# A hybrid attention and RWKV layer on eight cores: the sums over w_ada move to TensorE, and the steps in the scan one tick forward

## The chip, the cores and the metric

The kernel runs on the 8 cores of one Trainium2 chip. Each core works on its own 128 of 1024 tokens; the cores exchange nothing, so each computes what it needs of the others' tokens itself. The metric is the device time of the slowest core in microseconds (us). The profile shows one execution, on its slowest core. PE is TensorE, DVE VectorE, ACT ScalarE, POOL GpSimd and SP SyncE.

## The reference

```python
c_act = jax.nn.silu(c)
mod = einsum('bd,de->be', c_act, w_ada) + b_ada            # 1024 x 3072
shift, scale, gate = split(mod, 3)
h = rms_norm(x, g_pre) * (1.0 + scale) + shift             # (1024, 1024)
proj = h @ w_in                                            # q, k, v, gates, rwkv inputs
y_att = axial_gqa_attention(q, k, v, ...)                  # 8 query heads, 2 kv heads
r, kr, vr, wd, ad = split(centered_shift(rwkv_in, taps))
y_rwkv = bidir_rwkv7(r, kr, vr, wd, ad, ...)               # 8 heads of 64, forward and backward
#   step: S = S*w_t - (S kk_t) akk_t^T + v_t k_t^T ;  y_t = S r_t
mixed = concat(y_att * silu(g_att), y_rwkv * silu(g_rwkv))
out = x + gate * rms_norm(mixed @ w_out, g_post)
```

All is float32.

## The kernel before, in words

**Head (function `project`, up to about 93 us).** x lies transposed: 8 tiles X[:, k] of 128 channels, each 1040 columns (8 chunks of 128 tokens with one neighbour on each side). ScalarE squares the tiles, TensorE sums the squares over channels with a matrix of ones (L628), VectorE takes the reciprocal of the root (L503), and every tile is multiplied by it: tiles 4 and 6 on VectorE (L514), the others on GpSimd (L295). Meanwhile `shift` and `scale` are made from c (silu in CACT, 128 x 8) and the first 2048 columns of w_ada, 8 rows of 128 x 2048 (1 MB each) that come through a ring of five buffers. Rows 1 and 3 go through TensorE in 16 matmuls with one column each (L635); the six others are scaled and added on VectorE in two passes each (L508, L511), and TensorE sums that accumulator over partitions (L639). Small VectorE instructions (L517 to L525) make the factors AM and BM. Then VectorE computes h tile by tile (L534, and L538 for the edges), ScalarE copies its high part to HH (L343), and the low part HL is subtracted on VectorE (even tiles, L545) and on GpSimd (odd tiles, L299).

**Slots.** TensorE then projects slot after slot of 128 columns of w_in, 8 tiles times three products times 1040 columns (L659). ScalarE and GpSimd split the weights into high and low parts ahead of it (L339, L279).

**Attention and the first two pairs (function `prepare_and_attend`, up to about 382 us).** The 8 RWKV heads are 4 pairs. For each pair there are 3 steps of the class `Prepare` (i = 3 x pair + 0 to 2; 9 chunks in all: 7 of other tokens, the own one twice). A step makes decays, keys, masked products and tokens. When a pair's 3 steps are through, VectorE turns its 32x32 diagonal blocks (`blocks_turned`, L1014), GpSimd inverts them by 62 dependent pairs of instructions (`substitute`, L1036, L1038), and VectorE turns the inverses (`inverses_turned`, L1048). Pairs 0 and 1 are prepared here; the inversion of pair 1 runs at the start of the scan.

**Scan (function `scan`, about 382 to 618 us).** The order is written out by hand in 48 ticks. The 9 chunks of a pair are 5 duos; duo d begins at tick BEGIN[d] and goes through the stages 0 (products with the inverses, L1445, which wait for the pair's turned inverses), 1 to 3 (rounds: TensorE L1458, VectorE L1374), 4 (solve, L1467), 5 (state map, or for the own chunks their outputs, L1487 to L1489 on TensorE and L1390 on VectorE). After that the state is passed on chunk by chunk (L1405 to L1415 on VectorE). In each tick every engine goes through its part in order; the steps of pairs 2 and 3 (i = 6 to 11) are woven in at STEPS_AT. Each engine's queue is in order, so what stands ahead of an instruction in a tick delays it.

```python
BEGIN = [t0 + 2 * j for t0 in (0, 10, 22, 32) for j in range(NDUO)]
STEPS_AT = {7: 6, 9: 7, 13: 8, 17: 9, 19: 10, 23: 11}
FIRST_STEP, FIRST_RATES_AT = 6, 5
SUBSTITUTE_AT = {1: (0, 9), 2: (14, 21), 3: (24, 31)}
```

**End (`finish_layer`).** Group norm, gates, w_out and the residual, up to 646 us.

## Time and profile before

| | |
|---|---|
| runs, median (lowest to highest) | 649.66 us (648.72 to 651.85) |
| profiled execution, its own time | 649.83 us |
| span of the slowest core | 648.1 us (the eight: 641.8 to 648.1) |
| busy: PE, DVE | 516.1 (80%), 409.3 (63%) |
| busy: ACT, POOL | 199.7 (31%), 246.7 (38%) |
| mean granted clock of the shown core | 0.883 |

The span in 40 slices of 16.2 us; a digit is the busy share in tenths:

```profile
PE   4942679999999989689877868879897599159975
DVE  0498753548476238577577654997879955065746
POOL 0095365446544010000289338820089518810000
PEclk9855699999999999899678958898999789669979
```

PEclk is the clock granted to TensorE, 1.00 being 2.4 GHz and 0.50 the other level, 1.2 GHz. A busy PE is not one at its peak, and idle time of an engine matters only where another engine waits for it.

### The profile page before, as it was taken

The page shows a single profiled execution, that of the slowest core. Times are in us where ns is not written, and L with a number is a line of the kernel's source. Part 1 is how long each engine was busy: PE and PEld are TensorE (multiplying, and loading weights), DVE is VectorE, ACT ScalarE, POOL GpSimd, SP SyncE. Part 2 cuts the span into 40 slices and gives each one's busy share as a digit, 9 for nine tenths or more (in the row PEclk, how much of TensorE's full clock was granted, in tenths as well). Part 3 has the DMA queues.
Part 4 walks back from the last instruction along what each step waited for, and adds up shares of the span by engine and source line. Part 5 has one row for each costly group of instructions (what it writes and reads, how often), then busy time and mean ns, then how long its engine had stood idle before and what let it go on. Part 6 is the DMA issues. An engine that isn't in the chain of part 4 may idle for free. (4 is left out here: it accounts for less than half of the span.)

```text
span 648.1 us, 10119 instructions; the slowest of 8 cores (641.8 to 648.1 us)
## 1 busy us (share of the span) xinstructions
PE 516.1 (80%) x4058; PEld 432.7 (67%) x4058; DVE 409.3 (63%) x682; ACT 199.7 (31%) x419; POOL 246.7 (38%) x304
## 2 busy tenths in 40 slices
PE   4942679999999989689877868879897599159975
PEld 2642669999999978456545657768786488148832
DVE  0498753548476238577577654997879955065746
ACT  3400255333333224356314412344324232002120
POOL 0095365446544010000289338820089518810000
PEclk9855699999999999899678958898999789669979
DMA  8994111352352375210000020000000000005360
GB/s 232 332 315 135 33 47 52 85 185 97 108 169 66 123 231 189 73 50 25 1 0 1 1 74 2 26 26 25 1 3 1 0 2 3 0 1 163 100 129 33
DMA packets 15119, 50.83 MB, mean 78 GB/s; under 512 B 1504, under 2 KB 4960, under 8 KB 14048
## 3 DMA queue, kind: packets, MB, share of 16 engines
q1 hardware_dynamic: 15072, 50.18, 25.6%
q8 instruction: 32, 0.52, 0.3%
q14 instruction: 15, 0.12, 0.1%
HBM read 44.41 MB, written 5.77 MB: 77 GB/s over the span
## 5 line engine op out<-in xcount | busy, mean ns | idle before, releaser
L659 PE MATMUL PS<-HH,SPLIT 128*128 128x390 f32 x528 | 105.6, 330 | 10.6 <-DVE HL L545 8.3
L659 PEld LDWEIGHTS PS<-HH,SPLIT 128*128 128x128 f32 x528 | 87.3, 192 | 14.4 <-issue 9.2
L1038 POOL TENSOR_TENSOR XS<-XS,TMP 128x31 f32<-128x31 f32 (+15 forms) x124 | 73.2, 591 | 9.7
L1036 POOL TENSOR_TENSOR TMP<-NT,XS 128x31 f32<-128x31 f32 (+15 forms) x124 | 69.6, 561 | 9.7
L659 PE MATMUL PS<-HL,SPLIT 128*128 128x390 f32 (+1 forms) x264 | 57.5, 326 | 0.0
L1031 POOL MEMSET XS<- 128x1024 f32 x4 | 3.8, 952 | 138.3 <-DVE NT L1014 118.3
L1374 DVE TENSOR_TENSOR PLACE<-PS,RH 128x512 f32<-128x512 f32 (+1 forms) x60 | 37.2, 635 | 28.5 <-PE PS L1458 27.1
L553 DVE SCALAR_TENSOR_TENSOR X<-PS,PRM,X 128x128 f32<-128x128 f32 x72 | 19.4, 343 | 53.1 <-ACT X L355 53.1
L1458 PE MATMUL PS<-PLACE 128*128 128x128 f32 x288 | 44.9, 301 | 6.0 <-DVE PLACE L1374 6.0
L1467 PE MATMUL PS<-PLACE,INV 32*32 32x128 f32 x576 | 21.6, 288 | 31.2 <-DVE PLACE L1374 31.0
L1458 PEld LDWEIGHTS PS<-PLACE 128*128 128x128 f32 x288 | 38.5, 206 | 11.6 <-DVE PLACE L1374 8.1
L279 POOL TENSOR_TENSOR SPLIT<-WR,SPLIT 128x1024 fp32r<-128x1024 f32 x11 | 27.8, 2527 | 45.7 <-ACT SPLIT L339 45.7
L564 DVE RECIPROCAL X<-X 128x1024 f32<-128x1024 f32 (+1 forms) x6 | 36.1, 6012 | 12.6 <-ACT X L365 12.6
L659 PEld LDWEIGHTS PS<-HL,SPLIT 128*128 128x128 f32 x264 | 43.6, 191 | 0.0
L1467 PEld LDWEIGHTS PS<-PLACE,INV 32*32 32x32 f32 x576 | 15.5, 111 | 34.5 <-DVE PLACE L1374 32.6
L1337 ACT ACTIVATE PLACE<-PS 128x512 f32<-128x512 f32 (+1 forms) x20 | 11.2, 560 | 81.3 <-PE PS L1467 81.3
L698 PEld LDWEIGHTS PS<-HO,WR 128*128 128x128 f32 x256 | 29.4, 191 | 5.9 <-DMA WR<-in_w_slots 4.9
L698 PE MATMUL PS<-HO,WR 128*128 128x128 f32 (+1 forms) x256 | 30.5, 277 | 3.1 <-DMA WR<-in_w_slots 3.0
L295 POOL TENSOR_TENSOR X<-X,RSTD 128x1040 f32<-128x1040 f32 x6 | 19.8, 3337 | 33.0 <-DVE RSTD L503 33.0
L974 PE MATMUL PS<-DG,KAL 128*128 128x128 f32 x72 | 19.7, 363 | 13.4 <-DVE SB L937 10.3
L511 DVE SCALAR_TENSOR_TENSOR LEFT<-LEFT,CACT 128x1024 f32<-128x1024 f32 x10 | 26.7, 2744 | 0.0
L1048 DVE STREAM_TRANSPOSE INV<-XS 128x1024 f32<-128x1024 f32 x8 | 14.9, 1922 | 18.5 <-POOL XS L1038 18.5
(240 smaller groups left out, 1146.8 us busy)
## 6 DMA issues: line engine op xcount, KB each, us to landing
WR<-in_w_slots SPq DMA_DIRECT2D x27, 512.0 KB, 5.3
LEFT<-in_w_ada SPq DMA_DIRECT2D x8, 1024.0 KB, 17.8
keys<-X SPq DMA_DIRECT2D x8, 576.0 KB, 4.6
KR<-keys SPq DMA_DIRECT2D x12, 384.0 KB, 3.9
X<-in_xt SPq DMA_DIRECT2D x8, 520.0 KB, 10.7
RSTD<-in_w_ada SPq DMA_DIRECT2D x4, 512.0 KB, 4.3
LEFT<-in_w_ada SPq DMA_DIRECT2D x4, 512.0 KB, 4.6
CS<-in_consts SPq DMA_DIRECT2D x2, 512.0 KB, 11.9
```

Source lines behind the costliest of these rows:

```text
L279: pool.tensor_tensor(WL[:, n % 2], WR[:, n % WRING], WH[:, n % 2].bitcast(F32), ALU.subtract).then_inc(g_wl, 1)
L295: pool.tensor_tensor(X[:, k], X[:, k], RSTD[:, :], ALU.mult).then_inc(g_xn, 1)
L511: dve.scalar_tensor_tensor(out=a, in0=wt, scalar=CACT[:, k:k + 1], in1=a, op0=ALU.mult, op1=ALU.add).then_inc(d_acc, 1)
L564: dve.reciprocal(r, r).then_inc(d_rin, 1)
L659: m = pe.matmul(PS[:, slot_banks(n) + b, 0:hi - lo], w[:, n % 2, k, :], h[:, k, lo:hi], start=(k == 0 and term == 0), stop=(k == KD - 1 an ...
L698: m = pe.matmul(o, WR[:, n % WRING, k, :], h[:, k, :], start=(k == 0), stop=(k == KD - 1))
L974: pe.matmul(kappa, m["KA"][:, u, at], m["DG"][:, at], start=True, stop=True)
L1036: link(pool.tensor_tensor(t, NT[:, j + 1:32, j].unsqueeze(2).broadcast_to((P, low, left)), XS[:, j, 0:left].unsqueeze(1).broadcast_to((P, ...
L1038: step = pool.tensor_tensor(XS[:, j + 1:32, 0:left], XS[:, j + 1:32, 0:left], t, ALU.add)
L1374: dve.tensor_tensor(W[:, u, 0:n], PS[:, bank(d), 0:n], rh, ALU.add).then_inc(d_w[u], 1)
L1458: last = pe.matmul(head(PS[:, bank(d)], d, c, h), ZT[:, u, (2 * c + h) * P:(2 * c + h + 1) * P], src, start=True, stop=True)
L1467: last = pe.matmul(head(PS[q, bank(d)], d, c, h), INV[q, p % 2, 1, 2 * pos + h], head(W[q, u], d, c, h), start=True, stop=True)
```

## The change

In the head, all 8 rows of w_ada go through TensorE: the silu of c is spread over 32 columns (CB) as the stationary matrix, the row's 4 blocks of 512 columns are streamed, and each block's result goes to another group of 32 partitions of one PSUM bank, added up over the rows. ScalarE copies the bank to MODS (in HO's place), four transposes with the identity turn it into columns, and VectorE makes AM and BM. The accumulator is gone; six row buffers instead of five; w_slots[0] and the constants with the identity are loaded between rows of w_ada. All tiles of x are normalised on VectorE; odd tiles of h are computed on ScalarE, even ones on VectorE, all low parts are VectorE's. In the scan, pair 2 begins at tick 20 instead of 22 and pair 3 at 30 instead of 32, the steps stand one tick earlier, the blocks are turned at the end of the tick of a pair's last step, and the inverses in the tick ahead of the pair's begin. For that, TOK (the tokens) and SA1, SB1 (the own masked products) get a third buffer in the memory of LEFT, and are picked by pair modulo 3.

```diff
@@ -153,10 +153,12 @@
-        ADA = 5
-        WA = [LEFT[:, u * 2 * D:(u + 1) * 2 * D] for u in range(ADA)]
-        ACC = LEFT[:, ADA * 2 * D:(ADA + 1) * 2 * D]
-        SQX = [LEFT[:, (ADA + 1) * 2 * D:(ADA + 1) * 2 * D + XW], HO[:, :, :].rearrange("p a b -> p (a b)")]
+        in_left = 6
+        WA = [LEFT[:, k % in_left * 2 * D:(k % in_left + 1) * 2 * D] for k in range(KD)]
+        own_h = HO[:, :, :].rearrange("p a b -> p (a b)")
+        SQX = [LEFT[:, in_left * 2 * D:in_left * 2 * D + XW], own_h]
+        CB = LEFT[:, in_left * 2 * D + XW:][:, 0:KD * 32].rearrange("p (k n) -> p k n", k=KD)
+        MODS = own_h[:, 0:HALF]
@@ -216,14 +216,15 @@
                 for k in range(KD):
-                    if k >= ADA and k - ADA in ROWS_BY_PE:
-                        sp.wait_ge(p_ada, ROWS_BY_PE.index(k - ADA) + 1)
-                    elif k >= ADA:
-                        sp.wait_ge(d_acc, 2 * ROWS_BY_DVE.index(k - ADA) + 2)
-                    sp.dma_start(WA[k % ADA], w_ada[k * P:(k + 1) * P, 0:2 * D]).then_inc(s_ada[k % ADA], 16)
-                for n in range(WRING):
+                    if k >= in_left:
+                        sp.wait_ge(p_ada, k - in_left + 1)
+                    sp.dma_start(WA[k], w_ada[k * P:(k + 1) * P, 0:2 * D]).then_inc(s_ada[k], 16)
+                    if k == 3:
+                        sp.dma_start(WR[:, 0], w_slots[0]).then_inc(s_w[0], 16)
+                    if k == 5:
+                        sp.dma_start(CST[:, :], consts[:, 0:KEPT]).then_inc(s_ident, 16)
+                for n in range(1, WRING):
                     sp.dma_start(WR[:, n], w_slots[n]).then_inc(s_w[n], 16)
-                sp.dma_start(CST[:, :], consts[:, 0:KEPT]).then_inc(s_cst, 16)
@@ -289,14 +289,7 @@
                         pool.tensor_tensor(GSUM, GSUM, WGR[k % 2], ALU.add).then_inc(g_gate, 1)
-                pool.wait_ge(d_rs, 1)
-                for k in NORMED_BY_POOL:
-                    pool.wait_ge(s_x[k], 16)
-                    pool.tensor_tensor(X[:, k], X[:, k], RSTD[:, :], ALU.mult).then_inc(g_xn, 1)
                 low(0)
-                for k in range(1, KD, 2):
-                    pool.wait_ge(a_hh, k + 1)
-                    pool.tensor_tensor(HL[:, k], X[:, k], HH[:, k].bitcast(F32), ALU.subtract).then_inc(g_hl, 1)
@@ -337,17 +330,30 @@
                     act.activation(WH[:, n % 2], WR[:, n % WRING], ACT.Copy).then_inc(a_wh, 1)
-                high(0)
-                for k in range(KD):
+                def modulate(k):
+                    act.wait_ge(d_xn, k + 1)
+                    act.activation(X[:, k], X[:, k], ACT.Identity, scale=AM[:, k:k + 1], bias=BM[:, k:k + 1]).then_inc(a_h, 1)
+                def h_high(k):
                     act.activation(HH[:, k], X[:, k], ACT.Copy).then_inc(a_hh, 1)
+                high(0)
+                act.wait_ge(p_ada, KD)
+                act.activation(MODS, PS[:, 6, :], ACT.Copy).then_inc(a_mods, 1)
+                act.wait_ge(d_mod, 2)
+                modulate(1)
+                for k in range(0, KD, 2):
+                    h_high(k)
+                    if k + 3 < KD:
+                        modulate(k + 3)
+                    h_high(k + 1)
                     act.wait_ge(p_mm, n + 1)
-                    act.wait_ge(g_hl, KD // 2)
-                    act.wait_ge(d_hl, KD // 2)
+                    act.wait_ge(d_hl, KD)
@@ -497,52 +505,47 @@
-                for n, k in enumerate(ROWS_BY_DVE):
-                    if n == 1:
-                        dve.wait_ge(a_rs, 1)
-                        dve.reciprocal(RSTD[:, :], RSTD[:, :]).then_inc(d_rs, 1)
-                    dve.wait_ge(s_ada[k % ADA], 16 * (k // ADA + 1))
-                    for h in (0, 1):
-                        a, wt = ACC[:, h * D:(h + 1) * D], WA[k % ADA][:, h * D:(h + 1) * D]
-                        if n == 0:
-                            dve.tensor_scalar(a, wt, CACT[:, k:k + 1], None, ALU.mult).then_inc(d_acc, 1)
-                        else:
-                            dve.wait_ge(d_acc, 2 * n + h - 1)
-                            dve.scalar_tensor_tensor(out=a, in0=wt, scalar=CACT[:, k:k + 1], in1=a, op0=ALU.mult, op1=ALU.add).then_inc(d_acc, 1)
+                dve.wait_ge(a_rs, 1)
+                dve.reciprocal(RSTD[:, :], RSTD[:, :]).then_inc(d_rs, 1)
                 dve.wait_ge(d_rs, 1)
-                for k in NORMED_BY_DVE:
+                for k in range(KD):
+                    dve.wait_ge(s_x[k], 16)
                 dve.wait_ge(p_mod, 1)
-                dve.tensor_tensor(AM[:, :], PS[:, 6, KD:2 * KD], prms("b_scale", 0, KD), ALU.add)
-                dve.tensor_tensor(BM[:, :], PS[:, 6, 0:KD], prms("b_shift", 0, KD), ALU.add).then_inc(d_sum, 1)
-                for n in range(1, len(ROWS_BY_PE) + 1):
-                    dve.wait_ge(d_sum, n)
-                    for to, first in ((AM, KD), (BM, 0)):
-                        last = dve.tensor_tensor(to[:, :], PS[:, 6, 2 * KD * n + first:2 * KD * n + first + KD], to[:, :], ALU.add)
-                    last.then_inc(d_sum, 1)
-                dve.wait_ge(d_sum, len(ROWS_BY_PE) + 1)
+                turned_mods = PS[:, 7, :].rearrange("p (b g r) -> p g b r", b=4, g=4)[:, :, :, 0]
+                by_group = lambda a: a.rearrange("p (g b) -> p g b", g=2)
+                dve.tensor_tensor(by_group(AM[:, :]), turned_mods[:, 2:4], by_group(prms("b_scale", 0, KD)), ALU.add)
+                dve.tensor_tensor(by_group(BM[:, :]), turned_mods[:, 0:2], by_group(prms("b_shift", 0, KD)), ALU.add).then_inc(d_sum, 1)
+                dve.wait_ge(d_sum, 1)
                 def modulate(k):
-                    if k in NORMED_BY_POOL:
-                        dve.wait_ge(g_xn, NORMED_BY_POOL.index(k) + 1)
+                    dve.wait_ge(d_xn, k + 1)
+                    dve.tensor_scalar(X[:, k], X[:, k], AM[:, k:k + 1], BM[:, k:k + 1], ALU.mult, ALU.add).then_inc(d_hm, 1)
+                def edges(k):
+                    if k in H_BY_ACT:
+                        dve.wait_ge(a_h, H_BY_ACT.index(k) + 1)
                     else:
-                        dve.wait_ge(d_xn, NORMED_BY_DVE.index(k) + 1)
-                    dve.tensor_scalar(X[:, k], X[:, k], AM[:, k:k + 1], BM[:, k:k + 1], ALU.mult, ALU.add).then_inc(d_mod, 1)
-                    dve.wait_ge(d_mod, k + 3)
+                        dve.wait_ge(d_hm, H_BY_DVE.index(k) + 1)
                     dve.tensor_tensor(ends, ends, edge, ALU.mult).then_inc(d_h, 1)
+                def h_low(k):
+                    dve.wait_ge(a_hh, k + 1)
+                    dve.tensor_tensor(HL[:, k], X[:, k], HH[:, k].bitcast(F32), ALU.subtract).then_inc(d_hl, 1)
                 modulate(0)
-                for k in range(KD):
+                edges(0)
+                for k in range(1, KD, 2):
+                    edges(k)
                         modulate(k + 1)
-                    if k % 2 == 0:
-                        dve.wait_ge(a_hh, k + 1)
-                        dve.tensor_tensor(HL[:, k], X[:, k], HH[:, k].bitcast(F32), ALU.subtract).then_inc(d_hl, 1)
+                    h_low(k - 1)
+                    if k + 1 < KD:
+                        edges(k + 1)
+                    h_low(k)
@@ -627,16 +630,17 @@
                     m.then_inc(p_sq, 1)
-                pe.wait_ge(d_c, 2)
-                for n, k in enumerate(ROWS_BY_PE):
-                    pe.wait_ge(s_ada[k % ADA], 16 * (k // ADA + 1))
-                    for j in range(2 * KD):
-                        at = 2 * KD * (n + 1) + j
-                        m = pe.matmul(PS[:, 6, at:at + 1], WA[k % ADA][:, j * P:(j + 1) * P], CACT[:, k:k + 1], start=True, stop=True)
+                groups = [slice(32 * j, 32 * j + 32) for j in range(4)]
+                pe.wait_ge(d_cb, 1)
+                for k in range(KD):
+                    pe.wait_ge(s_ada[k], 16)
+                    for j, rows in enumerate(groups):
+                        m = pe.matmul(PS[rows, 6, :], CB[:, k], WA[k][:, j * HALF:(j + 1) * HALF], start=(k == 0), stop=(k == KD - 1))
                     m.then_inc(p_ada, 1)
-                pe.wait_ge(d_acc, 2 * len(ROWS_BY_DVE))
-                for j in range(2 * KD):
-                    m = pe.matmul(PS[:, 6, j:j + 1], ACC[:, j * P:(j + 1) * P], ONES[:, 0:1], start=True, stop=True)
+                pe.wait_ge(a_mods, 1)
+                pe.wait_ge(s_ident, 16)
+                for j in range(4):
+                    m = pe.transpose(PS[:, 7, j * P:(j + 1) * P], MODS[:, j * P:(j + 1) * P], cst("ident"))
@@ -739,9 +740,14 @@
         m["SA"], m["RH"] = sb("SA", [P, 2, NU, 2, CH]), sb("RH", [P, 2, NU, 4 * HD])
-        m["TOK"] = sb("TOK", [P, 2, OTHERS, 2, P])
+        TOK = sb("TOK", [P, 2, OTHERS, 2, P])
+        third = g["LEFT"][:, NU * PAIRS * P + 2 * UW:][:, 0:OTHERS * 2 * P]
+        SA1, SB1 = sb("SA1", [P, 2, 2, 2, CH]), sb("SB1", [P, 2, 2, 2, CH])
+        own_third = g["LEFT"][:, NU * PAIRS * P + 2 * UW + OTHERS * 2 * P:]
+        for u, (name, two) in enumerate((("SA1", SA1), ("SB1", SB1))):
+            m[name] = [two[:, 0], two[:, 1], own_third[:, u * 4 * CH:(u + 1) * 4 * CH].rearrange("p (h z n) -> p h z n", h=2, z=2)]
+        m["TOK"] = [TOK[:, 0], TOK[:, 1], third.rearrange("p (c a n) -> p c a n", c=OTHERS, a=2)]
         m["SB"] = sb("SB", [P, 2, STEP, CH])
-        m["SA1"], m["SB1"] = sb("SA1", [P, 2, 2, 2, CH]), sb("SB1", [P, 2, 2, 2, CH])
@@ -1237,10 +1243,9 @@
 NDUO = len(DUOS)
-BEGIN = [t0 + 2 * j for t0 in (0, 10, 22, 32) for j in range(NDUO)]
-STEPS_AT = {7: 6, 9: 7, 13: 8, 17: 9, 19: 10, 23: 11}
-FIRST_STEP, FIRST_RATES_AT = 6, 5
-SUBSTITUTE_AT = {1: (0, 9), 2: (14, 21), 3: (24, 31)}
+BEGIN = [t0 + 2 * j for t0 in (0, 10, 20, 30) for j in range(NDUO)]
+STEPS_AT = {6: 6, 8: 7, 12: 8, 16: 9, 18: 10, 22: 11}
+FIRST_STEP, FIRST_RATES_AT = 6, 4
@@ -1361,9 +1366,6 @@
                         R.scaled_keys(dve, FIRST_STEP)
-                    for p, (t0, t1) in SUBSTITUTE_AT.items():
-                        if t == t0 and p * NSTEP >= FIRST_STEP:
-                            R.blocks_turned(dve, p)
@@ -1424,8 +1426,10 @@
                         R.scaled_keys(dve, i + 1)
-                    for p, (t0, t1) in SUBSTITUTE_AT.items():
-                        if t == t1 - 1:
+                    if own_step(t) is not None:
+                        R.blocks_turned(dve, own_step(t) // NSTEP)
+                    for p in range(1, PAIRS):
+                        if t == BEGIN[p * NDUO] - 1:
```

TensorE in the head, between the squares (from LEFT and HO by ONES) and slot 0 (HH by SPLIT). Before:

```order
L628 MATMUL PS<-HO,ONES 128x390 x2
L628 MATMUL PS<-HO,ONES 128x260
L635 MATMUL PS<-CACT,LEFT 128x1 x32
L639 MATMUL PS<-ONES,LEFT 128x1 x16
L659 MATMUL PS<-HH,SPLIT 128x390 x2
```

And now:

```order
L631 MATMUL PS<-HO,ONES 128x390 x2
L631 MATMUL PS<-HO,ONES 128x260
L638 MATMUL PS<-LEFT 32x512 x32
L643 MATMUL PS<-CST,HO 128x128 x4
L660 MATMUL PS<-HH,SPLIT 128x390 x2
```

The one-column matmuls have gone; 32 of 512 columns and 4 transposes have come.

VectorE in the scan around the turned blocks of pair 2 (NT), which end the keys of step 9 (KI, DG, EM). Before, with the own solution RE and tick 13's two rounds (PLACE from PS, RH) ahead of these keys:

```order
L903 TENSOR_TENSOR SA<-PS,CST 128x3x128 x2
L1390 SCALAR_TENSOR_TENSOR RE<-RR,EMU,PS 64x128 x4
L1374 TENSOR_TENSOR PLACE<-PS,RH 128x512 x2
L937 TENSOR_TENSOR SB<-PS,CST 128x768
...
L884 TENSOR_TENSOR EM<-EM,PRM 128x3
L1014 STREAM_TRANSPOSE NT<-ND 128x1024
L1374 TENSOR_TENSOR PLACE<-PS,RH 128x512
```

And now:

```order
L909 TENSOR_TENSOR SA<-PS,CST 128x3x128 x2
L1376 TENSOR_TENSOR PLACE<-PS,RH 128x512
L943 TENSOR_TENSOR SB<-PS,CST 128x768
...
L890 TENSOR_TENSOR EM<-EM,PRM 128x3
L1020 STREAM_TRANSPOSE NT<-ND 128x1024
L1392 SCALAR_TENSOR_TENSOR RE<-RR,EMU,PS 64x128 x4
L1376 TENSOR_TENSOR PLACE<-PS,RH 128x512 x3
```

The own solution and a tick's rounds have moved behind the turned blocks.

VectorE around the turned inverses of pair 3 (INV from XS). Before, a tick with a state map (PLACE from PS, CST) and two rounds stands between them and tick 32, in which pair 3 begins:

```order
L1415 SCALAR_TENSOR_TENSOR SF<-S,PRM,SF 128x128
L1048 STREAM_TRANSPOSE INV<-XS 128x32x32 x2
L1381 TENSOR_TENSOR PLACE<-PS,CST 128x512
L1374 TENSOR_TENSOR PLACE<-PS,RH 128x256
L1374 TENSOR_TENSOR PLACE<-PS,RH 128x512
```

And now:

```order
L1417 SCALAR_TENSOR_TENSOR SF<-S,PRM,SF 128x128
L1054 STREAM_TRANSPOSE INV<-XS 128x32x32 x2
L1376 TENSOR_TENSOR PLACE<-PS,RH 128x512
L1411 SCALAR_TENSOR_TENSOR ST<-S,EM,PLACE 128x128
L1414 SCALAR_TENSOR_TENSOR S<-PS,PRM,ST 128x128
```

The tick behind the inverses is now the one in which pair 3 begins.

## Rows read from the trace of the kernel before

**Rows 1.** Stretch 40 to 60 us: length, busy time (instructions) by engine, clock, DMA.
```profile
40.00:60.00 20.00, 0.00 (x0) 0.00 (x0) 20.00 (x8) 1.06 (x1) 17.03 (x6) 0.50 0.75 237
```
**Rows 2.** The head in order of time: start, duration, engine, line, idle before.
```profile
26.30 5.21 PE L635 MATMUL PS<-CACT,LEFT 128*128 128x1 f32 x32 [0.46 <-DMA LEFT<-in_w_ada]
...
32.62 6.99 PE L635 MATMUL PS<-CACT,LEFT 128*128 128x1 f32 x32 [1.12 <-DMA LEFT<-in_w_ada]
33.76 26.75 DVE L511 SCALAR_TENSOR_TENSOR LEFT<-LEFT,CACT 128x1024 f32<-128x1024 f32 x10
33.92 19.83 POOL L295 TENSOR_TENSOR X<-X,RSTD 128x1040 f32<-128x1040 f32 x6 [32.98 <-DVE RSTD L503]
...
46.98 1.06 ACT L339 ACTIVATE SPLIT<-WR 128x1024 fp32r<-128x1024 f32 x1 [19.82 <-DMA WR<-in_w_slots]
...
60.43 2.38 DVE L514 TENSOR_TENSOR X<-X,RSTD 128x1040 f32<-128x1040 f32 x2
...
60.56 6.99 PE L639 MATMUL PS<-ONES,LEFT 128*128 128x1 f32 x32 [20.95 <-DVE LEFT L511]
...
68.69 0.82 DVE L534 TENSOR_SCALAR X<-X,AM,BM 128x1040 f32<-128x1040 f32 x1
```
**Rows 3.** Slot 0 in order of time, and the start of slot 1.
```profile
69.76 2.03 ACT L343 ACTIVATE HH<-X 128x1040 fp32r<-128x1040 f32 x2 [21.72 <-DVE X L538]
...
70.86 1.24 DVE L545 TENSOR_TENSOR HL<-X,HH 128x1040 fp32r<-128x1040 f32 x1 [0.20 <-ACT HH L343]
71.86 2.50 POOL L299 TENSOR_TENSOR HL<-X,HH 128x1040 fp32r<-128x1040 f32 x1 [14.83 <-ACT HH L343]
72.02 2.90 DVE L534 TENSOR_SCALAR X<-X,AM,BM 128x1040 f32<-128x1040 f32 x1
...
90.80 0.72 PE L659 MATMUL PS<-HH,SPLIT 128*128 128x390 f32 x3 [0.60 <-POOL HL L299]
...
93.04 0.75 PE L659 MATMUL PS<-HH,SPLIT 128*128 128x390 f32 x3 [0.55 <-POOL SPLIT L279]
```
**Rows 4.** The first 12 us from slot 1 on, columns as in rows 1.
```profile
93.00:105.00 12.00, 11.96 (x74) 11.95 (x75) 4.32 (x16) 8.11 (x12) 3.94 (x3) 1.00 0.46 131
```
**Rows 5.** The scan in order of time, TensorE and VectorE.
```profile
394.53 1.08 PE L1467 MATMUL PS<-PLACE,INV 32*32 32x128 f32 x32
...
397.63 0.91 PE L807 MATMUL PS<-LEFT 128*128 128x384 f32 x2
...
454.83 1.43 DVE L1390 SCALAR_TENSOR_TENSOR RE<-RR,EMU,PS 64x128 f32<-64x128 f32 x4 [0.49 <-PE PS L1489]
456.29 1.29 DVE L1374 TENSOR_TENSOR PLACE<-PS,RH 128x512 f32<-128x512 f32 x2
...
467.27 1.90 DVE L1014 STREAM_TRANSPOSE NT<-ND 128x1024 f32<-128x1024 f32 x1
...
512.51 3.68 DVE L1048 STREAM_TRANSPOSE INV<-XS 128x1024 f32<-128x1024 f32 x2 [0.21 <-POOL XS L1038]
...
529.43 1.95 DVE L1014 STREAM_TRANSPOSE NT<-ND 128x1024 f32<-128x1024 f32 x1
...
569.77 3.68 DVE L1048 STREAM_TRANSPOSE INV<-XS 128x1024 f32<-128x1024 f32 x2 [18.32 <-POOL XS L1038]
...
577.61 1.13 PE L1445 MATMUL PS<-SA,INV 32*32 32x128 f32 x32
```
**Rows 6.** TensorE in order of time: fp32 matmuls, full and in groups of 64 columns.
```profile
8.70 3.81 PE L628 MATMUL PS<-LEFT,ONES 128*128 128x390 f32 x6 [8.70 <-ACT LEFT L329]
...
15.18 1.91 PE L628 MATMUL PS<-LEFT,ONES 128*128 128x390 f32 x6
...
454.08 0.27 PE L1487 MATMUL PS<-SA,PLACE 128*64 128x128 f32 x1
454.13 0.27 PE L1489 MATMUL PS<-SB,LEFT 128*64 128x128 f32 x1
...
454.72 1.16 PE L1458 MATMUL PS<-PLACE 128*128 128x128 f32 x8
```

50 lines of the change are left out of this document (23 added, 27 removed).

## The prediction

> **What bounds the kernel now.** I read the table of stretches first, then the head in order of time, then slot 0, then the scan in order of time. The busy shares of the whole span say little: TensorE is 80% busy, but that is a mean over a dense projection and two stretches in which it stands idle.
>
> The head. TensorE computes nothing between 40 and 60 us, while VectorE is busy for every microsecond of it, at a granted clock of 0.50 [rows 1]. VectorE adds rows of w_ada: ten passes in 26.75 us, 2.7 us each, while GpSimd normalises x beside it for 19.83 us; a VectorE pass of the same length with GpSimd silent takes 1.19 us (2.38 for two). TensorE sums the accumulator in 6.99 us, seven tiny VectorE instructions take 1.1 us more, and the modulation starts at 68.69 us [rows 2]. The data was there long before: the weights that are queued behind the last w_ada row had landed at 46.98 us [rows 2]. So the head is bound by VectorE, and by how it collides with GpSimd. Then slot 0: VectorE's modulation of a tile takes 0.82 us alone [rows 2] and 2.90 us beside GpSimd's 2.50 us subtraction, which happens once in two tiles; TensorE waits for these and reaches slot 1 at 93.04 us [rows 3]. From there it is busy without a break (11.96 of 12 us) [rows 4]. Whatever is won before 93 us stays won.
>
> The scan (382 to 618 us). GpSimd inverts the 32x32 blocks of one pair in 43.1 us for pair 2 (from 469.2, where the turned blocks are ready, to 512.5) and 38.4 us for pair 3 (531.4 to 569.8). VectorE waits for it 18.32 us at pair 3 and 0.21 us at pair 2 [rows 5]. So the chain is: VectorE and TensorE up to the turned blocks of pair 2 (467.27), GpSimd, three ticks up to the turned blocks of pair 3 (529.43), GpSimd, and the ticks behind it.
>
> **The change part by part, against the profiled execution (649.83 us, span 648.1; the median of the runs, 649.66, is the same number for this purpose).**
>
> Loads. W_ada rows 1 and 3 land at 26.30 and 32.62 us [rows 2], so a 1 MB row takes 3.16 us and nothing but the transfers sets it. Behind row 3 the change puts w_slots[0] (0.5 MB, 1.6 us), and behind row 5 the constants (0.375 MB, 1.2 us). Row 7 lands at 32.62 + 4 x 3.16 + 1.6 + 1.2 = 48.1 us, later than now, but nothing waits on the ring any more: rows 6 and 7 need TensorE to be done with rows 0 and 1, about 27 us.
>
> TensorE sums all eight rows: 32 matmuls of 512 columns, four for each row, whose outputs lie in four different groups of 32 partitions. Three fp32 matmuls, 1040 columns in all, take 1.91 us at the high clock and 3.81 at the low one (warmed up at 15.18, just started at 8.70) [rows 6]; less the last one's tail of some 0.2, 512 columns cost 0.84 to 0.94 or 1.77 to 1.88 us. Do the four run side by side? No row shows a 128-row, 32-column form. Bounds: together, 0.86 to 1.8 us a row; one after another, 3.4 to 7.1 us. The nearest rows are the two-group form 128*64: its records start 0.05 us apart, those of the full 128*128 form 0.13 us apart (eight in 1.16, less the last one's 0.27) [rows 6]. Two groups do overlap, with different moving data; I take four together, and the low clock that this stretch has now, 1.8 us.
>
> The Trainium skill ("TensorE: Matmul & The Clock Gate", Part 3, measured speedups) gives 2.38x for three column tiles, not 3x. By that rule the sum grows by some 0.4 us at the end of the chain; the rows here show the full factor for two.
>
> Chain behind row 7: 48.1, matmuls 1.8, ScalarE copies a 512-column bank, 0.6 (it takes 1.02 for 1040 columns, [rows 3]), plus 0.4 of handing over, four 128-column transposes at the low clock 1.8, VectorE three small instructions instead of seven, 0.5 of the 1.1 us. Modulation starts at 53.2 instead of 68.69: **15.5 us**. Hidden on the way: VectorE's eight normalisations, 8 x 1.19 = 9.5 us from 33.8 (where the first add after the reciprocal starts now), done by 43.4, or by 46 if GpSimd's low part of slot 0 disturbs them; the cover is gone only beyond 53. The 256-element copy that spreads c is done at 5 us, in VectorE's idle time.
>
> Slot 0. GpSimd has no part in it now. For two tiles VectorE has one modulation (0.82), two edges (0.1 each) and two low parts (1.16 from start to start, 70.86 to 72.02), 3.4 us; ScalarE one modulation and two high parts, 3 x 1.0. The first low part starts 2.4 us in, the last ends 15.4 us in, then TensorE's last tile, 1.7 as now (90.80 to 92.49), and 0.6 for hand-overs: slot 1 starts 17.7 us behind the modulation's start, not 93.04 - 68.69 = 24.35: **6.6 us**. Head together 22.1 us.
>
> Scan, up to the blocks of pair 2. Steps start at tick 6, not 7. On TensorE tick 4 starts at 394.53 and tick 5, with the rates of step 6, at 397.63: 3.1 us. Tick 13 with its two rounds (1.29) and own solution (1.43) falls behind the turning, and tick 4's round (0.7) comes into the stretch in which VectorE is full: 2.0 us [rows 5]. The blocks are ready **5.1 us** earlier. What is queued behind the moved turning is tick 13 on VectorE, 1.9 us late, which nobody on the chain needs.
>
> GpSimd, pair 2: 43 us as now, with the same two steps (9 and 10) beside it. From the inverse of pair 2 to the blocks of pair 3 it is three ticks in both, but 20 to 22 are full where 21 to 23 were thin. Now 516.2 to 529.43, 13.2 us. After: off-products 1.9 at the low clock, copy 0.8, round 2.0, step 11's products 1.6 and masks 1.0, then on TensorE solve, round, off-products (3 x 1.07), keys and own products 2.3, masks 1.3 and the state's pass 1.3: about 14.6. **-1.4 us**.
>
> GpSimd, pair 3: 38 us as now. Behind it, now, a tick is still between the inverse (ready 573.45) and the first off-products at 577.61 [rows 5]; after, they follow at once, since BEGIN is 30 and the turning stands at 29. TensorE's solve and round ahead of them were free to run during the 18 us wait. **4.1 us**. Everything behind is the same order of ticks.
>
> Scan together 5.1 - 1.4 + 4.1 = 7.8 us. The third buffers cost no instruction. Sum: 22.1 + 7.8 = 29.9; 649.8 - 29.9 = **620 us**.
>
> **Rivals.**
> 1. The head's gain stands, the scan's doesn't: GpSimd gets slower by what is packed beside it, or the thicker ticks 20 to 22 eat the rest. For: the pair-2 inversion is 4.8 us longer than pair 3's for VectorE's work beside it. Against: tick 31 goes on any account. 649.8 - 22.1 - 0 to 3 = 625 to 628 us.
> 2. Slot 0 doesn't get shorter, as ScalarE and VectorE hand tiles to each other in turns, with 0.2 us at each hand-over, as now [rows 3]: 649.8 - 15.5 - 7.8 = 626.5.
> 3. More: the high clock stays during the w_ada sums (some 2 us less), the scan loses two whole ticks of 4.9 us (236 us for 48 ticks, 2.0 us more than the sum), and the hand-overs of slot 0 cost nothing (0.6): 615, or 613 where ticks 20 to 22 don't get longer either.
> 4. Slower: the four column groups run one after another, at the low clock. 32 x 1.77 = 56.6 us from 26.3 us ends at 82.9; the chain behind it (1.0, 1.8, 0.5) starts the modulation at 86.2, 17.5 us late; less 6.6 and 7.8, the kernel is 3.1 us slower, at 653. It decides from 1.67 us a matmul on, where the sums end at 79.8 and all gains are used up. For: no row has the form. Against: the 128*64 rows.
>
> **How the numbers follow.** This kernel's measurement tells 0.5% (3.2 us) from no change. Forecast (617 to 624) 0.55; rival 1 0.14; rival 2 0.12; rival 3 0.14; rival 4 0.05. Rival 4 lies on the bound of 653: 0.02 within, 0.03 slower. So faster 0.95, same 0.02, slower 0.03. The range takes in rivals 1 to 3 and leaves out 4: 613 to 629.
>
> **What would show it.** In the changed profile: the last ada matmuls of line 638 end about 50 us, with the gap between rows set by a DMA; line 526 starts near 53; slot 1 begins near 71, and no GpSimd instruction but one weight split lies in slot 0. Records of the 32-column form start near 0.2 us apart at the high clock, not 0.4 or 0.8. In the scan the pair-3 inverse is still waited for (about 15 to 20 us), the off-products of pair 3 start within 1 us of it, and GpSimd's pair-2 run keeps 43 us. Wrong I am if the sums go one after another, if VectorE's normalising runs past 53 us, or if the wait for pair 3's inverse is gone and another engine ends last.

## The result: 634 us, not 620

| | |
|---|---|
| before, median of 4 runs (lowest to highest) | 650.75 us (648.72 to 653.19) |
| after, median of 4 runs | 634.01 us (632.81 to 635.32) |
| ratio, 95% interval | 0.9742 (0.97 to 0.9784) |
| profiled execution of after, span of its slowest core | 634.17 us, 632.4 us |

The change makes the kernel 2.6% faster, 16 to 17 us. The prediction said 29.9 us, with a range that ended at 629. So it was wrong in size, and the trace says where: the head gave what was forecast and a little more, and the scan, which was to get 7.8 us shorter, got longer, by 7.3 us in the median of the eight cores and by 8.4 us from slowest core to slowest core.

The page of after, 40 slices of 15.8 us, to be laid beside the slices shown for before:

```profile
PE   4746999999999896898678686869587699259975
DVE  0376427485572385775777547886577775255746
POOL 0020355554440100002894288300598018820000
PEclk9957999999999998996789578989698799769989
```

TensorE's 2, 6 and 7 in the fourth to sixth slices have become 6, 9 and 9, and GpSimd's 9 and 5 in the third and fourth a 2 and a 0. But in the scan (from the 24th slice on, 364 us) TensorE has two 6s and a 5 up to the 30th, where before it showed 7s to 9s from the 25th on.

**The head.** First the stretch of [rows 1] and 12 us behind the start of slot 1, as in [rows 4], and two short stretches for the clock (the columns are those of [rows 1]); then TensorE and VectorE of after in order of time:

```profile
40.00:60.00 20.00, 10.62 (x44) 5.42 (x37) 11.38 (x19) 8.50 (x9) 0.00 (x0) 0.59 0.73 253
72.00:84.00 12.00, 12.00 (x76) 11.99 (x75) 4.04 (x16) 8.07 (x12) 4.66 (x4) 1.00 0.33 126
24.00:27.00 3.00, 2.44 (x18) 0.31 (x16) 1.27 (x1) 1.28 (x2) 0.00 (x0) 1.00 0.98 322
45.00:47.50 2.50, 1.94 (x8) 0.20 (x8) 0.00 (x0) 0.00 (x0) 0.00 (x0) 0.50 1.00 346
```

```profile
24.31 1.07 PE L638 MATMUL PS<-LEFT 128*32 128x512 f32 x8
...
45.36 1.94 PE L638 MATMUL PS<-LEFT 128*32 128x512 f32 x8 [3.75 <-DMA LEFT<-in_w_ada]
47.97 1.85 PE L638 MATMUL PS<-LEFT 128*32 128x512 f32 x8 [0.67 <-DMA LEFT<-in_w_ada]
50.55 0.65 PE L643 MATMUL PS<-CST,HO 128*128 128x128 f32 x4 [0.73 <-ACT HO L343]
...
69.60 0.75 PE L660 MATMUL PS<-HH,SPLIT 128*128 128x390 f32 x3 [0.40 <-POOL SPLIT L279]
```

```profile
32.42 11.46 DVE L513 TENSOR_TENSOR X<-X,RSTD 128x1040 f32<-128x1040 f32 x8
51.24 0.17 DVE L517 TENSOR_TENSOR AM<-PS,PRM 128x8 f32<-128x8 f32 x1 [7.36 <-PE PS L643]
...
51.80 0.82 DVE L526 TENSOR_SCALAR X<-X,AM,BM 128x1040 f32<-128x1040 f32 x1
```

What the reader is to see: each row of w_ada is summed in 1.1 us (granted clock 1.00 between 24 and 27 us) or 1.9 us (0.50 between 45.0 and 47.5) and then TensorE waits for the next DMA; the last sum ends at 49.8, the modulation starts at 51.80 instead of 68.69 [rows 2], and slot 1 at 69.60 instead of 93.04 [rows 3]. VectorE's eight normalisations end at 43.9, hidden as foreseen. In the stretch from 72 to 84 us TensorE is busy without a break, and of the 23.4 us won at slot 1, 23.1 are left where the scan begins: VectorE's first round addition of it starts at 364.06, before at 387.13 us (medians of the eight cores: 359.8 and 383.3).

**The scan.** All times below are counted from that first round addition, medians of the eight cores (which lie within 1 to 3 us of each other at each point). "Masks of step 7" is the start of the masking of that step's first products (L909 in after), "turned" the start of the turning:

| milestone | before | after | difference | predicted |
|---|---|---|---|---|
| masks of step 7 | 44.5 | 40.6 | -3.9 | |
| masks of step 8 | 66.1 | 67.5 | +1.4 | |
| blocks of pair 2 turned | 80.1 | 82.3 | +2.2 | -5.1 |
| masks of step 9 | 89.8 | 97.6 | +7.8 | |
| inverse of pair 2 turned | 125.3 | 133.2 | +7.9 | -5.1 |
| blocks of pair 3 turned | 142.2 | 152.2 | +10.0 | -3.7 |
| inverse of pair 3 turned | 182.7 | 192.8 | +10.1 | -3.7 |
| last state applied | 231.6 | 238.9 | +7.3 | -7.8 |

VectorE and TensorE of after where the largest loss is made (446.39 is the turning of pair 2's blocks, 82.3 in the table; VectorE's work of tick 13 stands behind it; [rows 5] has the same turning at 467.27), with the clock of TensorE's three groups behind the gap:

```profile
446.39 1.91 DVE L1020 STREAM_TRANSPOSE NT<-ND 128x1024 f32<-128x1024 f32 x1
448.23 1.39 DVE L1392 SCALAR_TENSOR_TENSOR RE<-RR,EMU,PS 64x128 f32<-64x128 f32 x4
449.64 1.29 DVE L1376 TENSOR_TENSOR PLACE<-PS,RH 128x512 f32<-128x512 f32 x2
454.36 0.69 DVE L1376 TENSOR_TENSOR PLACE<-PS,RH 128x512 f32<-128x512 f32 x1 [3.43 <-PE PS L1462]
...
462.03 1.02 DVE L909 TENSOR_TENSOR SA<-PS,CST 128x384 f32<-128x384 f32 x2 [1.48 <-PE PS L902]
```

```profile
442.73 0.56 PE L983 MATMUL PS<-LEFT,SB 128*128 128x64 f32 x4
450.39 1.93 PE L1471 MATMUL PS<-PLACE,INV 32*32 32x128 f32 x32 [7.11 <-DVE PLACE L1376]
452.25 2.08 PE L1462 MATMUL PS<-PLACE 128*128 128x128 f32 x8
454.25 1.80 PE L1449 MATMUL PS<-SA,INV 32*32 32x128 f32 x32
```

```profile
450.30:456.10 5.80, 5.71 (x73) 4.60 (x74) 1.32 (x3) 1.59 (x4) 4.94 (x12) 0.53 0.01 3
```

And the first group of TensorE behind the same turning in the kernel before:

```profile
469.80 1.16 PE L1458 MATMUL PS<-PLACE 128*128 128x128 f32 x8 [2.68 <-DVE PLACE L1374]
```

TensorE has nothing for 7.11 us, because the additions of tick 13 (L1376) stand behind decays, keys and turning on VectorE. Then its next three groups run at the low clock (0.53 granted; 1.93, 2.08, 1.80 us; in the experiment that fills this gap, below, the same three take 1.08, 1.16 and 1.08 us), and VectorE waits 3.43 us in its turn. Before the change the idle time at this place was 2.68 us.

GpSimd was not what pair 2 waited for:

```profile
490.04 0.25 POOL L1044 TENSOR_TENSOR XS<-XS,TMP 128x31 f32<-128x31 f32 x1
519.05 0.95 POOL L1037 MEMSET XS<- 128x1024 f32 x1 [28.76 <-DVE NT L1020]
```

```profile
497.81 3.70 DVE L1054 STREAM_TRANSPOSE INV<-XS 128x1024 f32<-128x1024 f32 x2
...
517.02 1.97 DVE L1020 STREAM_TRANSPOSE NT<-ND 128x1024 f32<-128x1024 f32 x1
...
557.50 3.67 DVE L1054 STREAM_TRANSPOSE INV<-XS 128x1024 f32<-128x1024 f32 x2 [15.97 <-POOL XS L1044]
```

It was done at 490.3, VectorE came to turn the result at 497.8 with no wait in front (0.21 us in [rows 5]), and GpSimd then stood idle for 28.76 us until pair 3.

### The profile page after: what moved, and what is told of

It is laid out like the page before. It is cut to its first block and busy times, and to the rows that moved or that the text cites. A ratio compares the mean times of both kernels' runs of the same rounds, so it can differ in the third digit from the quotient of the medians.

```text
span 632.4 us, 10042 instructions; the slowest of 8 cores (625.0 to 632.4 us)
## 1 busy us (share of the span) xinstructions
PE 507.7 (80%) x4030; PEld 415.1 (66%) x4030; DVE 383.8 (61%) x673; ACT 205.5 (32%) x424; POOL 216.1 (34%) x294
## 5 line engine op out<-in xcount | busy, mean ns | idle before, releaser
L660 PE MATMUL PS<-HH,SPLIT 128*128 128x390 f32 x528 | 104.0, 329 | 4.6 <-DVE HL L538 4.2
L1376 DVE TENSOR_TENSOR PLACE<-PS,RH 128x512 f32<-128x512 f32 (+1 forms) x60 | 37.2, 635 | 34.7 <-PE PS L1462 33.3
L1462 PE MATMUL PS<-PLACE 128*128 128x128 f32 x288 | 49.0, 320 | 2.2 <-DVE PLACE L1376 2.2
L1462 PEld LDWEIGHTS PS<-PLACE 128*128 128x128 f32 x288 | 42.4, 224 | 8.4 <-issue 4.4
L1449 PE MATMUL PS<-SA,INV 32*32 32x128 f32 x576 | 24.4, 315 | 27.0 <-DVE INV L1054 24.2
L1471 PE MATMUL PS<-PLACE,INV 32*32 32x128 f32 x576 | 22.3, 294 | 22.5 <-DVE PLACE L1376 22.2
L1449 PEld LDWEIGHTS PS<-SA,INV 32*32 32x32 f32 x576 | 17.6, 123 | 31.0 <-DVE INV L1054 25.0
L1471 PEld LDWEIGHTS PS<-PLACE,INV 32*32 32x32 f32 x576 | 15.8, 113 | 26.3 <-DVE PLACE L1376 24.4
L1339 ACT ACTIVATE PLACE<-PS 128x512 f32<-128x512 f32 (+1 forms) x20 | 11.1, 555 | 58.4 <-PE PS L1449 58.2
L980 PE MATMUL PS<-DG,KAL 128*128 128x128 f32 x72 | 17.8, 333 | 10.7 <-DVE SB L943 7.6
L1342 ACT ACTIVATE PLACE<-PS 128x512 f32<-128x512 f32 (+1 forms) x20 | 11.1, 557 | 42.3 <-PE PS L1471 42.1
## 6 DMA issues: line engine op xcount, KB each, us to landing
CS<-in_consts SPq DMA_DIRECT2D x2, 512.0 KB, 23.4
```

Source lines behind the costliest of these rows:

```text
L660: m = pe.matmul(PS[:, slot_banks(n) + b, 0:hi - lo], w[:, n % 2, k, :], h[:, k, lo:hi], start=(k == 0 and term == 0), stop=(k == KD - 1 an ...
L980: pe.matmul(kappa, m["KA"][:, u, at], m["DG"][:, at], start=True, stop=True)
L1376: dve.tensor_tensor(W[:, u, 0:n], PS[:, bank(d), 0:n], rh, ALU.add).then_inc(d_w[u], 1)
L1449: last = pe.matmul(PS[q, bank(d), (2 * c + h) * P:(2 * c + h + 1) * P], INV[q, p % 2, 0, 2 * pos + h], SA[q, p % 2, pos, h], start=True, s ...
L1462: last = pe.matmul(head(PS[:, bank(d)], d, c, h), ZT[:, u, (2 * c + h) * P:(2 * c + h + 1) * P], src, start=True, stop=True)
L1471: last = pe.matmul(head(PS[q, bank(d)], d, c, h), INV[q, p % 2, 1, 2 * pos + h], head(W[q, u], d, c, h), start=True, stop=True)
```

## The experiments

Each ran beside the kernel before on one chip; the medians of before there were 650.58 to 651.68 us. Ratios are to that, with 95% intervals. The kernel after was not run again beside them, so a difference from its 634.01 us is one between sessions, and the milestones, counted as in the table, are the finer measure. The diffs show the lines that matter; where more was edited, the text says so.

### Head and scan apart

Head alone: the changed kernel with the old tables of the scan (the blocks and inverses are turned by the old table too, which the diff leaves out).

```diff
-BEGIN = [t0 + 2 * j for t0 in (0, 10, 20, 30) for j in range(NDUO)]
-STEPS_AT = {6: 6, 8: 7, 12: 8, 16: 9, 18: 10, 22: 11}
+BEGIN = [t0 + 2 * j for t0 in (0, 10, 22, 32) for j in range(NDUO)]
+STEPS_AT = {7: 6, 9: 7, 13: 8, 17: 9, 19: 10, 23: 11}
+SUBSTITUTE_AT = {1: (0, 9), 2: (14, 21), 3: (24, 31)}
```

> The changed kernel with the tables of the scan as they were (steps in ticks 7 to 23, begins 0, 10, 22, 32, the inverse of pair 1 turned at the end of tick 8): the head and slot 0 alone. Theory S (the new placing of the scan costs time): the scan's first round of VectorE starts 23 us earlier than in the kernel before and the stretches behind it are as long as they were there, so 625 to 628 us, 7 to 9 us less than the whole change. Rival H (the scan got longer because of something that the new head leaves behind, not because of its own order): this kernel has the long scan too, about 634 to 635 us.

Measured: 631.07 us (628.67 to 631.9), ratio 0.9694 (0.966 to 0.9727). Scan alone: the kernel before with the new tables and third buffers.

> The kernel before with the new placing of the scan and its third buffers, head and slot 0 as they were. Theory S: the scan is 8 us longer, 656 to 659 us, slower than the kernel before. Rival H: no longer than before, 648 to 651 us. The prediction's own terms (5.1 - 1.4 + 4.1 us won) would give 642 us.

Measured: 656.65 us, ratio 1.0087 (1.0055 to 1.0119). The milestones are those of before in the first (80.2, 125.5, 142.4, 231.5) and those of after in the second (82.3, 133.7, 153.0, 239.7). So the loss is in the placing of the scan's steps itself, and the head has no part in it. Its size depends on the measure: 7 to 8 us by the milestones, but 3 us from head alone to after (631.07 to 634.01) and 5 from before to scan alone (651.47 to 656.65) by the medians of the runs.

Head alone came 3 us above its band, and the head's gain is 20 us by the medians. Its slot 1 starts about as early as in after (68.8 to 70.1 us against 69.0 to 69.6, on the cores whose rows show a start), but its scan begins at 363.2 us against 359.8; the scan of scan alone, too, begins 2.4 us later than that of before (385.7 against 383.3). So these microseconds lie between slot 1 and the scan, where the kernels are the same, and their cause is open. Besides, the two cores that end last in head alone (628.9 and 629.8 us) had a granted clock of 0.86, the other six (621.6 to 626.4 us) 0.89 to 0.90.

### Three local causes: an inverse turned late, blocks turned early

The inverse of pair 1 turned one tick earlier:

```diff
-                        if t == BEGIN[p * NDUO] - 1:
+                        if t == BEGIN[p * NDUO] - (2 if p == 1 else 1):
```

> The changed kernel with the inverse of pair 1 turned at the end of tick 8 instead of 9, as before the change; pairs 2 and 3 stay. Theory B (the first off-products of pair 1 wait for a turning in the tick directly ahead of them, and the step of tick 8 to 12 stands behind that): from the masks of step 7 to those of step 8 it takes 22 us again instead of 26.7, and the kernel takes 629 to 630 us. Theories A and C (loss from even ticks for the steps; loss from the blocks being turned ahead of tick 13's rounds): no change, 633.5 to 635 us.

Measured: 634.59 us, ratio 0.975 (0.9725 to 0.9774). The masks of step 8 stayed at 67.4: at the end of tick 8 the turning still stood behind the decays and keys that follow step 7 and moved only from 55.6 to 53.0 us. Before the change it stood at 40.8. The edit was too weak for its question, so it was put properly, ahead of step 7's work (and left out at tick 9):

```diff
+                    if t == 8:
+                        R.inverses_turned(dve, 1)
```

> The changed kernel with the inverse of pair 1 turned at the start of tick 8, ahead of step 7's work on VectorE (as it stood ahead of step 7's masks before the change), instead of at the end of tick 9. Theory B (off-products of tick 10 wait 2.16 us for the turning, and TensorE's clock is low after it): from the scan's first round to the masks of step 8 it takes 65 us instead of 67.5, and 631 to 632 us in all. Rival D (the same VectorE work in another order): 67.5 us again and 634 us.

Measured: 632.24 us, ratio 0.9726 (0.971 to 0.9743). The masks of step 8 came at 64.7 instead of 67.5, as theory B said, and the blocks of pair 2 at 79.5 instead of 82.3; at the end of the scan 0.9 us was left of it (238.0). A real cause up to pair 2's blocks, and a small one at the end.

The blocks of pair 2 turned behind tick 13's additions:

```diff
-                    if own_step(t) is not None:
-                        R.blocks_turned(dve, own_step(t) // NSTEP)
+                    if own_step(t) == 11:
+                        R.blocks_turned(dve, 3)
+                    if t == 13:
+                        R.blocks_turned(dve, 2)
```

> The changed kernel with the blocks of pair 2 turned at the end of tick 13 instead of 12, so behind tick 13's own solution and rounds on VectorE. Theory C (the turning makes TensorE wait for tick 13's rounds, 7 us idle, after which its clock is low): TensorE's wait there goes, steps 9 and what follows start some 4 to 6 us earlier, 628 to 630 us, since GpSimd was ready 7.5 us before its inverse of pair 2 was turned. Theories A and B: the rounds of tick 13 are late anyway, GpSimd starts a tick later and uses up its 7.5 us, 634 to 636 us.

Measured: 634.64 us, ratio 0.9751 (0.9725 to 0.9777). Step 9's masks came 2.1 us earlier (95.5), but the blocks went to GpSimd 2.7 us later (85.0), and the inverse of pair 2 was turned at 133.5, as in after. Theory C has its mechanism and no gain: a swap between two queues.

### The steps in odd ticks

```diff
-STEPS_AT = {6: 6, 8: 7, 12: 8, 16: 9, 18: 10, 22: 11}
-FIRST_STEP, FIRST_RATES_AT = 6, 4
+STEPS_AT = {5: 6, 7: 7, 11: 8, 15: 9, 17: 10, 21: 11}
+FIRST_STEP, FIRST_RATES_AT = 6, 3
```

> The changed kernel with all six steps one tick earlier still (ticks 5, 7, 11, 15, 17, 21 instead of 6, 8, 12, 16, 18, 22), so back in odd ticks; begins 0, 10, 20, 30 and everything else as changed. Theory A (a step in an odd tick has the next, even tick's solve, round and off-products to fill TensorE while VectorE works on decays and keys; in an even tick it has only the next tick's rounds, so TensorE idles 3 to 7 us and then runs at the low clock): the blocks of pair 2 are turned 76 to 78 us behind the scan's first round instead of 82.3, the step from them to the masks of step 9 takes 10 to 11 us for three ticks instead of 15.6, and the kernel takes 622 to 627 us. Rival D (the ticks are just as full either way, VectorE's work sets the pace): only the start moves, by 3 us or nothing, 631 to 634 us.

Measured: 625.94 us (623.17 to 627.36), ratio 0.9611 (0.958 to 0.9642), 8 us faster than after. Blocks of pair 2 at 76.0; from there to step 9's masks 12.0 us for three ticks (15.3 in after, 9.7 before; I had said 10 to 11); last state applied at 228.9.

The edit does two things: it puts the steps into odd ticks, and it starts them earlier. The milestones tell the two apart. The masks of step 6 come at 20.4 instead of 23.2, so 2.8 us are the earlier start. From them to the blocks of pair 3, work of the same steps, it takes 121.0 us; in after it takes 129.0, before 115.4. So the odd ticks alone give back 8.0 of the 13.6 us lost in this stretch (3.5 of them up to pair 2's blocks), and 5.6 us stay lost although the steps stand in odd ticks.

The three groups of that place, on core 5 of this kernel:

```profile
440.63 2.08 PE L1462 MATMUL PS<-PLACE 128*128 128x128 f32 x8 [2.54 <-DVE PLACE L1376]
442.50 1.55 PE L1462 MATMUL PS<-RH,PLACE 128*128 128x128 f32 x8
444.09 1.08 PE L1471 MATMUL PS<-PLACE,INV 32*32 32x128 f32 x32
```

The idle time is 2.54 us, not 7.11, and the solve is no longer the first behind it. The groups of lines say the same of the whole span (busy, mean ns, idle before and its releaser), first after, then this kernel, each on its slowest core:

```profile
L1471 PE MATMUL PS<-PLACE,INV 32*32 32x128 f32 x576 | 22.3, 294 | 22.5 <-DVE PLACE L1376 22.2
```

```profile
L1471 PE MATMUL PS<-PLACE,INV 32*32 32x128 f32 x576 | 22.7, 299 | 6.6 <-DVE PLACE L1376 6.5
```

In after the solve waits 22.2 us in all for VectorE, 20 of them at five places where additions stand behind decays and keys (3.0, 3.3, 7.1, 2.8, 3.8). This sum can't be laid beside that of before (31.0 us), 21.1 of which are one wait behind pair 3's inverse.

Half of it: only pair 2's steps odd, {5: 6, 7: 7, 11: 8, 16: 9, 18: 10, 22: 11}.

> The changed kernel with only the steps of pair 2 in odd ticks (5, 7, 11); those of pair 3 stay in 16, 18 and 22. The odd ticks for all six give 8 us. Theory A, step by step: the blocks of pair 2 are turned at 76 us as there (6.3 us earlier), one tick more lies between them and step 9, whose masks come at 92 to 94 us instead of 97.6, and pair 3 keeps its own even-tick losses, blocks at 147 to 149 us instead of 152.2: 629 to 631 us. Rival: the begins at 20 and 30 and the ticks between set the end, and an earlier pair 2 alone gives nothing: 633 to 635 us.

Measured: 628.78 us, ratio 0.9651 (0.9627 to 0.9674). Blocks of pair 2 at 76.0, masks of step 9 at 91.1 (1 us better than foreseen), inverse of pair 2 at 127.2, blocks of pair 3 at 146.3: from blocks to blocks 70.3 us, as long as in after (69.9), against 65.4 with all six in odd ticks. Each pair pays for its own steps.

All six in odd ticks again, and the inverse of pair 1 first as well (at the start of tick 7):

> The kernel with the steps in odd ticks 5 to 21 (625.94 us in its own run), with the inverse of pair 1 turned at the start of tick 7 as well, ahead of step 7's work. In the even ticks that edit brought the masks of step 8 from 67.5 to 64.7 us and the blocks of pair 3 from 152.2 to 150.1. If the two causes are independent: masks of step 8 at 59 to 60 us instead of 61.9, and 623 to 625 us. If the odd ticks had already taken away what the edit gains: 61.9 and 626 us.

Measured: 626.23 us, ratio 0.9604 (0.9577 to 0.9631). Step 8's masks came later, 64.0 instead of 61.9, and neither alternative had that: here the early turning pushes step 7 back (masks at 41.7 instead of 36.2) and gives nothing.

### Why parity costs: clock, queue on TensorE, queue on VectorE

Idle time filled, so that the clock stays up:

```diff
+                    if t == 13:
+                        pe.wait_ge(R.a_tok, 3)
+                        for _ in range(24):
+                            pe.matmul(PS[:, 0, 0:P], cst("ident"), cst("ident"), start=True, stop=True)
```

> The changed kernel with 24 matmuls of 128 columns more on TensorE, ahead of its part of tick 13, where it stands idle for 7.11 us behind the blocks of pair 2; they write a bank that is free there, and their results are not used. They take about 5 us and end before VectorE delivers. Theory F (the low clock that follows the idle time is part of the loss: solve, round and off-products take 1.93, 2.08 and 1.80 us there instead of 1.1 each): from the turned blocks to the masks of step 9 it takes 12.5 to 13.5 us instead of 15.6, and the end of the scan comes 2 to 3 us earlier, 631 to 632 us. Rival (the clock costs nothing): 15.6 us and 634 us.

Measured: 645.02 us, ratio 0.9878 (0.9855 to 0.9902), 11 us slower. The placing was a mistake, and it teaches something. Two rows of core 5, TensorE and VectorE:

```profile
442.62 7.94 PE L1519 MATMUL PS<-CST 128*128 128x128 f32 x48 [6.32 <-ACT LEFT L1011]
```

```profile
456.15 0.56 DVE L886 TENSOR_TENSOR DG<-CST,EMU 128x384 f32<-128x384 f32 x1 [11.95 <-PE PS L983]
```

The wait for ScalarE's copy, which the edit adds, held TensorE 6.32 us, the fillers took 0.17 us a record behind it (0.12 in the next run), and the right sides (L983) queued behind them held VectorE for 11.95 us. Placed one tick later, 20 of them (`if t == 14`, `range(20)`), in the gap itself:

> The changed kernel with 20 matmuls of 128 columns more, placed where TensorE really idles: behind its part of tick 13 and ahead of tick 14 (7.11 us ahead of the solve, 79.2 to 86.3 us behind the scan's first round). The first try stood one tick too early, and what it waited for held up the right sides. They take 4.4 us, from about 80.2 to 84.7, end before VectorE's additions, and their results are not used. Theory F (the low clock behind the idle time costs): solve, round and off-products take 1.1 us each again instead of 1.93, 2.08 and 1.80; the masks of step 9 come at 94.5 to 96 us instead of 97.6, the kernel takes 631 to 633 us. Rival: the clock costs nothing here, 97.6 us and 634 us.

```profile
444.36 4.73 PE L1519 MATMUL PS<-CST 128*128 128x128 f32 x40 [0.87 <-ACT LEFT L1011]
450.67 1.08 PE L1471 MATMUL PS<-PLACE,INV 32*32 32x128 f32 x32 [1.58 <-DVE PLACE L1376]
451.67 1.16 PE L1462 MATMUL PS<-PLACE 128*128 128x128 f32 x8
452.76 1.08 PE L1449 MATMUL PS<-SA,INV 32*32 32x128 f32 x32
```

```profile
450.60:453.90 3.30, 3.23 (x73) 2.71 (x74) 1.30 (x3) 1.56 (x4) 2.75 (x8) 1.00 0.00 0
```

Measured: 631.69 us, ratio 0.9685 (0.9651 to 0.9719), step 9's masks at 95.6, the end of the scan at 236.9. Useless work makes the kernel 2 us faster (2.0 by the milestones, 2.3 by the medians of the runs, whose intervals alone would not settle it): at a granted clock of 1.00 the three groups take 1.08, 1.16 and 1.08 us. So 2 us of the loss at this one place are the clock's.

Key products ahead of the tick's rounds and solve, on TensorE (shown; they are left out further down) and, for their masks, likewise on VectorE. This tests A1, that the key products' place in TensorE's queue is what costs:

```diff
                         R.alpha_products(pe, i)
+                        R.key_products(pe, i, i + 1 < PAIRS * NSTEP)
+                        if i % NSTEP == NSTEP - 1:
+                            R.own_products(pe, i)
                     for d, stage in at(t):
```

> The changed kernel, steps in even ticks, with the key products and own products of a step issued on TensorE directly behind its alpha products, ahead of the tick's off-products, rounds and solve, and their masks on VectorE likewise. Theory A1 (in an even tick these products queue behind a solve, a round and off-products, and VectorE waits 1.1 to 1.2 us for them at each of six steps): 3 to 6 us less, 628 to 631 us. Theory A (what counts is that TensorE runs out of work behind an even tick's step, 3.0, 3.3, 7.1, 2.8 and 3.8 us ahead of the next solve): those idle times stay, 633 to 636 us.

Measured: 635.81 us, ratio 0.9781 (0.9718 to 0.9844). It is ahead by 2.3 us at step 8's masks (65.2) and by 3.3 at the inverse of pair 2 (129.9), and even at pair 3's blocks (152.2). On core 5 the idle time ahead of the solve stays at three of the five places (3.50, 6.01 and 4.66 us) and is below 1.5 us at the two others. Between the inverse and pair 3's blocks the edit brings a wait of its own: the own products, now ahead of the solve, wait for ScalarE:

```profile
508.29 0.68 PE L954 MATMUL PS<-RR,KAL 64*128 64x128 f32 x4 [2.43 <-ACT ND L923]
```

So A1 doesn't explain the whole loss, and its edit gains nothing in the end; that the queue on TensorE has a share, up to pair 2's inverse, is not ruled out.

Decays and keys of the next step behind the additions of the next tick, steps still in even ticks. This is A2, that the additions' place in VectorE's queue is what costs:

```diff
-                    if i is not None and i + 1 < PAIRS * NSTEP:
-                        R.decays(dve, i + 1)
-                        R.scaled_keys(dve, i + 1)
...
+                    if STEPS_AT.get(t - 1, PAIRS * NSTEP) + 1 < PAIRS * NSTEP:
+                        R.decays(dve, STEPS_AT[t - 1] + 1)
+                        R.scaled_keys(dve, STEPS_AT[t - 1] + 1)
```

> The changed kernel, steps in even ticks as changed, with VectorE's order altered: the decays and scaled keys of the next step stand behind the rounds' additions of the following tick instead of ahead of them. Theory A2 (what parity changes is how long TensorE waits for additions that are queued behind 8 to 10 us of decays and keys): with the additions first TensorE's idle 7.11 us ahead of the solve of tick 14 goes, the masks of step 9 are at 90 to 93 us instead of 97.6, and the kernel takes 625 to 629 us although the steps stay in even ticks. Rival A1 (the queue on TensorE is what counts: solve, round and off-products ahead of the key products): VectorE's waits for the key products stay, little changes, 632 to 635 us; later decays may even make each step later.

Measured: 651.21 us, ratio 0.9986 (0.997 to 1.0002), 17 us slower than after. And with odd ticks:

> Both: steps in the odd ticks 5 to 21, and the decays and scaled keys behind the additions of the next tick. Theory A2: most of what the order of VectorE can win has been won by the odd ticks, where TensorE has the thick tick's work to do meanwhile, so 1 to 3 us less than the 625.94 us of the odd ticks, 622 to 625 us. Rival: the decays, being later, hold up the next step, and the even tick behind a step is the thick one: slower than the odd ticks alone, 627 to 631 us.

Measured: 658.09 us, ratio 1.0039 (0.9998 to 1.0079). Rows of ScalarE and TensorE of the first show what A2 left out:

```profile
425.24 0.52 ACT L851 ACTIVATE KAL<-TW 128x384 f32<-128x384 f32 x1 [11.14 <-DVE TW L844]
```

```profile
435.05 1.93 PE L1449 MATMUL PS<-SA,INV 32*32 32x128 f32 x32 [11.28 <-DVE INV L1054]
```

ScalarE waits 11.14 us for the decays, with its token copies queued behind them, and the turning of the inverse slips to 67.4, behind all of it. So A2's remedy fails, and these runs don't isolate its cause, since they held up ScalarE's queue too. One thing in them speaks for it: with the additions first it no longer matters which ticks the steps stand in. From step 6's masks to pair 3's blocks it takes 146.1 us in even and 146.9 us in odd ticks, where it took 129.0 and 121.0 without this edit.

### Slot 0, and the tail

Low parts of odd tiles back to GpSimd (VectorE leaves them out, and the waits are changed to match):

```diff
+                for k in range(1, KD, 2):
+                    pool.wait_ge(a_hh, k + 1)
+                    pool.tensor_tensor(HL[:, k], X[:, k], HH[:, k].bitcast(F32), ALU.subtract).then_inc(g_hl, 1)
```

> The changed kernel with the low parts of h for the odd tiles given back to GpSimd, as before the change; everything else of the new head stays. By the prediction's second term (6.6 us in slot 0, from VectorE and GpSimd slowing each other: 2.90 us for a modulation beside GpSimd's 2.50 us against 0.82 alone) slot 0 takes 22 to 24 us from the modulation's start to slot 1 instead of 17.8, and the kernel takes 638 to 641 us. Rival: the new split of the modulation between ScalarE and VectorE makes slot 0 short, not GpSimd's absence: 17 to 19 us and 633 to 635 us.

Rows of VectorE and GpSimd, core 3, the slowest here:

```profile
56.52 2.41 POOL L295 TENSOR_TENSOR HL<-X,HH 128x1040 fp32r<-128x1040 f32 x1 [18.68 <-ACT HH L343]
57.44 2.60 DVE L542 TENSOR_TENSOR HL<-X,HH 128x1040 fp32r<-128x1040 f32 x1 [0.92 <-ACT HH L343]
...
63.50 1.24 DVE L542 TENSOR_TENSOR HL<-X,HH 128x1040 fp32r<-128x1040 f32 x1 [0.33 <-ACT HH L343]
```

Measured: 638.9 us, ratio 0.9806 (0.9783 to 0.983). From the modulation's start (52.12) to slot 1 (73.83) 21.7 us, against 17.8 in after (core 5) and 24.35 before (core 6). The same VectorE instruction takes 2.60 us beside GpSimd and 1.24 alone. GpSimd's absence is 3.9 of slot 0's 6.6 us; the other 2.7 are left to the new split with ScalarE, which had no run of its own.

The head-alone kernel with the last inverse turned one tick later, `3: (24, 32)`:

> The kernel with the new head and the old tables of the scan (631.07 us in its own run), with one number changed: the inverse of pair 3 is turned at the end of tick 31 instead of 30, directly ahead of its begin in tick 32, so that VectorE's part of tick 31 is done while GpSimd still inverts. By the prediction's term for the tail (4.1 us; 3.8 us by the two traces, from the turned inverse to the last state applied, 50.1 to 46.3) it gains 3 to 4 us: 627 to 628 us, which would be faster than the whole change. Rival: VectorE's wait swallows it, and the turning is late by what tick 31 takes: no gain, 631 us.

Measured: 626.64 us, ratio 0.9635 (0.9617 to 0.9653). Last state applied at 229.2 against 231.5: the trace gives 2.3 us, the medians 4.4. So this one, the odd ticks (625.94) and the odd ticks with pair 1's inverse first (626.23) are the fastest versions, 7 to 8 us below after; their intervals overlap, and none is shown to be the best.

## Why the prediction was wrong, by its own steps

**Right: w_ada on TensorE.** Modulation 15.5 us earlier, measured 16.9. The last row landed near 47.9 as foreseen (48.1); the sum of the last row took 1.85 us (1.8); four transposes took 0.65 us where I took 1.8 at the low clock, and that is most of the surplus. The four column groups run together: a row of 4 x 512 columns takes 1.07 us at the high clock and 1.85 to 1.94 at the low one, and rival 4 (one after another, 3.4 to 7.1 us) is out. The rows of before put one matmul of 512 columns at 0.84 or 1.77 us and a tail of some 0.2, so four take the time of one.

By the factor of 2.38 for three tiles in the Trainium skill ("TensorE: Matmul & The Clock Gate", Part 3, measured speedups) the last row would, as an estimate, have cost 0.4 us more at the end of the chain. This trace doesn't show that: the last row took 1.85 us, and the measurement decides.

**Right: slot 0.** 6.6 us, measured 24.35 - 17.80 = 6.55; 3.9 of them are GpSimd's absence. Rival 2 is out. The head came out at 23.4 instead of 22.1.

**Wrong: "the blocks are ready 5.1 us earlier".** They were ready 2.2 us later. The 3.1 us of the earlier start are there (masks of step 6 at 23.2 instead of 26.8, 3.6 us). Between steps 6 and 8 they are lost: 44.3 us where it took 39.3, for the same steps and the same turning of pair 1's inverse. (At step 7's masks the gain of 3.9 only seems to stand, since that turning, 3.8 us, fell ahead of them before and behind them after.) Two edits each give most of these 5.0 us back, and they don't add: the turning ahead of step 7's work (41.4 us between steps 6 and 8) and the odd ticks (41.5). I moved the steps by one tick and priced a tick as if it didn't matter which. Behind a step VectorE works through 8 to 10 us of decays and keys. With the step in an odd tick TensorE has the next, even tick's solve, round and off-products for that time; with the step in an even tick only two rounds and a map. So TensorE idles more (34.4 us of waits from the scan's first round up to pair 3's blocks on core 5, against 24.4 on the same core before and 26.7 with odd ticks), and VectorE then waits for a slow TensorE. That the ticks' parity makes 8.0 us of the 13.6 lost up to pair 3's blocks is shown, and that of the clock 2 us at one place. That parity works through this cover is argued from the rows: neither A1's nor A2's edit isolates it. What makes the other 5.6 us is open.

**Wrong: "tick 13 on VectorE, 1.9 us late, which nobody on the chain needs".** TensorE's tick 14 needs it: 7.11 us idle. I asked who waits for tick 13's results on VectorE and not on TensorE, because I took GpSimd alone for the chain.

**Wrong: GpSimd binds pair 2.** Its run took the predicted time, 42.0 us (43 forecast), but VectorE and TensorE took 51 us from blocks to inverse where they had taken 45.2. With 0.21 us of wait before, the two were level, and I kept only one of them. From there to pair 3's blocks it was +2.1 us by the medians, where the prediction has 1.4. The size is an error of adding: the terms that it lists for this stretch make 15.4 us, not 14.6, and so 2.2 us more than before. With that the sum would have been 7.0 us for the scan and 621 us in all.

**Nearly right: the tail.** 4.1 forecast, 2.8 us by the medians (48.9 to 46.1), 3.8 on core 5. The off-products start 0.05 us behind the turning, as said.

Rival 1 named the outcome's side (the scan's gain doesn't come), but it priced the thicker ticks at 0 to 3 us on top of a lost gain; the scan ended 15.1 us above the forecast by the medians (7.8 + 7.3), 16.2 from slowest core to slowest core. Its reason (GpSimd slowed, or ticks 20 to 22) was not the cause either. (The lower end of rival 3 adds up to 614, not 613.) The range ended where the scan's gain is zero; nothing in it held a scan that gets worse, though where two chains are level, a disturbance of either can lengthen the scan. That is the error of the range.

## What to carry to other kernels

A static schedule of ticks is no row of equal boxes: before moving work by one, list what each engine has left to do behind it in both positions, since the long queue of one engine needs the thick part of the other as cover. Where a trace shows a wait of near zero between two chains, both bind, and each has to be priced. And keep a moved item's price apart from the price of its new neighbours: an experiment that shifts the whole block by one more tick costs a line or two and tells the two apart, if it is read from a milestone behind the start of the block and not from the kernel's time.

## What the runs showed of the hardware

- Idle time of TensorE of 7.11 us was followed by three groups at a granted clock of 0.53 (1.93, 2.08, 1.80 us); with 20 useless matmuls in that gap the granted clock was 1.00, and the groups took 1.08, 1.16 and 1.08 us.
- A VectorE subtraction over 128x1040 took 1.24 us alone and 2.60 us beside GpSimd's of the same kind (2.41 us, 2.74 for the next).
- Four fp32 matmuls of 512 columns into four groups of 32 partitions took 1.07 us together at the high clock and 1.9 at the low one.
- Relative to the scan's first round most milestones agree within 1 us between cores and between kernels with the same order, except on cores with a granted clock of 0.86 (up to 5 us later in head alone and with odd ticks), while the spans of the eight cores of one execution differ by up to 13 us. Effects of 2 us could be read there that the medians alone would not have settled.
